# RWKV chunk algebra moved from the two diagonal 64x64 tiles of TensorE to all four

### What does this kernel compute?

```python
RW_HEAD, RW_HEADS, SEQ = 64, 8, 1024
def step(s, inp):                     # one token, all heads
    r_t, w_t, k_t, v_t, a_t, b_t = inp
    sa = jnp.einsum('nhvk,nhk->nhv', s, a_t)
    s = (s * w_t[:, :, None, :] + sa[..., None] * b_t[:, :, None, :]
         + v_t[..., None] * k_t[:, :, None, :])
    return s, jnp.einsum('nhvk,nhk->nhv', s, r_t)
s_last, y = lax.scan(step, s_prev.astype(F32), seq)
```

### What was edited?

The operands of a unit of the second head (K, V, B and the inverse's products) now lie on the half opposite to that of its chunk (`side`), and X and XT are swapped for it: `new` holds XT for the first head and X for the second, `other` the transposes. `yy` then writes to the half `far`, and `zt` of the second head reads there. For it ScalarE copies the second head's `other` to the other partition half (`x_far`) after each level. A group is now eight chunks of both heads. LA and KA are made by one product of doubled width. After the levels the inverse is applied to B (BX), KA times BX is added to K, and A and the values enter unchanged; the first values and the product of inverse with A and values (UX) are gone. The transposes of A, B, K and V are products with the identity on all four tiles, the mask of the window products moves from behind the levels into level 1, and filler projections move one level down. New masks are made on GpSimd at the start. The core of the diff:

```diff
         def unit(c, h):
 
-            return NC // 2 * h + c // 2
+            return 8 * (c // 8) + 4 * h + c % 8 // 2
...
+            def in_half(g):
+
+                for c in range(8 * g, 8 * (g + 1)):
+                    for hh in range(2):
+                        yield c, hh, unit(c, hh), c % 8 // 2, tok(c), side(c, hh)
+
+            def first_products(j, g):
+
+                pe.wait_ge(sem("prep_made"), max(made(j, "ab"), made(j, "kp")))
+                Ap = sets[j % 2][0]
+                take(2 * g, 2 * g + 1)
+                for c, hh, u, s, q, far in in_half(g):
+                    hp = half_of(hh)
+                    m = mm(in_two(by_window(2 * g + hh)[q, s, :]), Ap[hp, c, :], BK[j % 2][hp, :, c, :])
+                m.then_inc(sem("lk_done"), 1)
+                give("la_ev ka_ev", 2 * g, 2 * g + 1)
...
-                def first_values(s):
-                    pe.wait_ge(sem("ka_ev"), 2 * j + s + 1)
-                    pe.wait_ge(sem("tk_ev"), 8 * (j + 1))
-                    take(2 + s)
-                    for c, u, q in in_half(s):
-                        m = mm(by_unit(2 + s)[q, u % 8, :], KA[q, u, :], Vt[q, u, :])
-                    m.then_inc(sem("w0_done"), 1)
-                    give("w0_ev", 2 + s)
-
-                def yy(l, s):
-
-                    pe.wait_ge(sem("la_ev"), 2 * j + s + 1)
-                    pe.wait_ge(sem("x_ev"), inverse_at(j, l - 1, s))
-                    take(s)
-                    for c, u, q in in_half(s):
-                        m = mm(by_unit(s)[q, u % 8, :], LA[q, u, :], X[q, u, :])
+                    give("tk_ev", 4, 7)
+
+                def yy(l, g):
+
+                    pe.wait_ge(sem("la_ev"), 2 * j + g + 1)
+                    pe.wait_ge(sem("x_ev"), inverse_at(j, l - 1, g))
+                    take(2 * g, 2 * g + 1)
+                    for c, hh, u, s, q, far in in_half(g):
+                        m = mm(pb[2 * g + hh][far, col64(s)], LA[q, u, :], (new if hh else other)[q, u, :])
                     m.then_inc(sem("yy_done"), 1)
-                    give("yy_ev", s)
-
-                def zt(l, s):
-
-                    pe.wait_ge(sem("yy_ev"), level_at(j, l, s))
-                    take(2 + s)
-                    for c, u, q in in_half(s):
-                        m = mm(by_unit(2 + s)[q, u % 8, :], Yc[q, u, :], XT[q, u, :])
+                    give("yy_ev", 2 * g, 2 * g + 1)
+
+                def zt(l, g):
+
+                    pe.wait_ge(sem("yy_ev"), level_at(j, l, g))
+                    pe.wait_ge(sem("far_ev"), inverse_at(j, l - 1, g))
+                    take(2 * g, 2 * g + 1)
+                    for c, hh, u, s, q, far in in_half(g):
+                        out = pb[2 * g + hh][q, col64(s)]
+                        m = mm(out, x_far[far, c // 2, :], Yc[far, u, :]) if hh else mm(out, Yc[q, u, :], new[q, u, :])
                     m.then_inc(sem("zt_done"), 1)
-                    give("zt_ev", 2 + s)
-
-                pe.wait_ge(sem("prep_made"), made(j, "kp"))
-                products(j, 2, 2, "ka_done", "ka_ev")
+                    give("zt_ev", 2 * g, 2 * g + 1)
...
                 yy(1, 0)
                 yy(1, 1)
-                first_values(0)
-                first_values(1)
-                beside(j, "decay")
-                zt(1, 0)
-                zt(1, 1)
-                beside(j, "rate")
-                after_level = {2: [("norm", 0, KT)], 3: [("r", 0, 4)], 4: [("r", 4, 8), ("v0", 0, 3)]}
-                for l in range(2, LAST):
-                    for product in (yy, zt):
-                        for s in range(2):
-                            product(l, s)
-                    for fill in after_level[l]:
-                        beside(j, *fill)
...
+                zt(1, 0)
+                zt(1, 1)
+                beside(j, "decay")
+                after_level = {2: [("rate", 0, KT)], 3: [("norm", 0, KT)], 4: [("r", 0, 8), ("v0", 0, 3)]}
+                for l in range(2, LAST):
+                    for product in (yy, zt):
+                        for g in range(2):
+                            product(l, g)
+                    for fill in after_level[l]:
+                        beside(j, *fill)
...
-                for s in range(2):
-                    pe.wait_ge(sem("zt_ev"), level_at(j, LAST, 0))
-                    pe.wait_ge(sem("w0_ev"), 2 * j + s + 1)
-                    pe.wait_ge(sem("tk_ev"), 8 * j + 4)
-                    take(2 * s, 2 * s + 1)
-                    for c, u, q in in_half(s):
-                        m = mm(both_banks(2 * s)[q, u % 8, :], XT[q, u, :], WX[q, u, :])
-                    m.then_inc(sem("ux_done"), 1)
-                    give("ux_ev_d" if s else "ux_ev_a", 2 * s, 2 * s + 1)
...
+                for g in range(2):
+                    over_units(g, "bx_ev", lambda c, hh, u, q, far: x_far[far, c // 2, :] if hh else new[q, u, :], Bt, BT_AT, RL_AT, "near")
+                beside(j, "v1", 0, 4)
+                for g in range(2):
+                    pe.wait_ge(sem("bx_ev"), 2 * j + g + 1)
+                    pe.wait_ge(sem("ka_ev"), 2 * j + g + 1)
+                    over_units(g, "window_ev", lambda c, hh, u, q, far: KA[q, u, :], BX, BX_AT, Q_AT, "far")
+
+
+                every = [(c, hh, half_of(hh), unit(c, hh)) for c in range(NC) for hh in range(2)]
+                pe.wait_ge(sem("tk_ev"), 4 * j + 2)
+                take(4, 7)
+                for c, hh, hp, u in every:
+                    m = mm(pb[7 if c % 2 else 4][hp, col64(c // 2)], At[tok(c), u, :], BX[tok(c), u, :])
+                m.then_inc(sem("window_done"), 1)
+                give("window_ev", 4, 7)
...
+                pe.wait_ge(sem("tk_ev"), 4 * (j + 1))
+                pe.wait_ge(sem("window_ev"), solved_ev(j, "kb1"))
                 take(2, 3)
-                for c, hp, u in every:
-                    mm(pb[2 + c % 2][hp, col64(c // 2)], Kt[tok(c), u, :], Vt[tok(c), u, :], c < 2, False)
-                beside(j, "v1", 4, 6)
-                pe.wait_ge(sem("ux_ev_a"), j + 1)
-                for c, hp, u in every:
-                    m = mm(pb[2 + c % 2][hp, col64(c // 2)], Bt[tok(c), u, :], UX[tok(c), u, 0:64], False, False)
+                for c, hh, hp, u in every:
+                    m = mm(pb[2 + c % 2][hp, col64(c // 2)], Kt[side(c, hh), u, :], Vt[side(c, hh), u, :], c < 2, False)
                 m.then_inc(sem("window_done"), 1)
                 readers["s_ready"] = 16 * j + 15
                 give("s_ready", 2, 3)
-                take(0, 1)
-                for c, hp, u in every:
-                    m = mm(pb[c % 2][hp, col64(c // 2)], UX[tok(c), u, 64:128], Bt[tok(c), u, :])
-                m.then_inc(sem("window_done"), 1)
-                give("window_ev", 0, 1)
...
+                def moved_far(l, g):
+
+                    act.wait_ge(sem("x_ev"), inverse_at(j, l, g))
+                    x = other[:, 8 * g + 4:8 * g + 8, :]
+                    copy(x_far[64:128, 4 * g:4 * g + 4, :], x[0:64])
+                    copy(x_far[0:64, 4 * g:4 * g + 4, :], x[64:128]).then_inc(sem("far_ev"), 1)
+
+                products_out(j, 1)
                 beside(j, "k0", "k1")
-                turned_out(1, Bt, 0)
-                turned_out(2, Bt, 1)
-                if j:
-
-                    act.wait_ge(sem("rw_done"), j)
-                    act.wait_ge(sem("mixer_stored"), 64 + 16 * j)
-                turned_out(3, WX[:, :, 64:128], 0)
-                turned_out(4, WX[:, :, 64:128], 1)
-                turned_out(5, Kt, 0)
-                turned_out(6, Kt, 1)
-                turned_out(7, Vt, 0)
-                turned_out(8, Vt, 1)
+                turned_out(1, Bt)
+                turned_out(2, At)
+                moved_far(0, 0)
+                moved_far(0, 1)
...
                 beside(j, "k2")
                 for l in range(1, LAST):
-                    for s in range(2):
-                        act.wait_ge(sem("yy_done"), level_at(j, l, s))
-                        copy(Yc[:, units(s), :], by_unit(s)).then_inc(sem("yy_ev"), 1)
-                    if l == 1:
-                        first_values(0)
-                        first_values(1)
+                    for g in range(2):
+                        act.wait_ge(sem("yy_done"), level_at(j, l, g))
+                        copy(two_units(Yc, g), two_banks(g)).then_inc(sem("yy_ev"), 1)
+                    moved_far(l, 0)
+                    moved_far(l, 1)
                     beside(j, *{1: ("decay", "square"), 2: ("rate",), 3: ("exps", "norm"), 4: ("root", "r")}[l])
...
+                first_level(j, 1)
                 beside(j, "k", "kk")
                 after_level = {1: ("decay",), 2: ("rate",), 3: ("norm", "kp"), 4: ()}
                 for l in range(1, LAST):
-                    for s in range(2):
-                        dve.wait_ge(sem("zt_done"), level_at(j, l, s))
```

(174 more changed lines are left out.)

142 lines of the change are left out of this document (64 added, 78 removed).

### What did one profiled run look like?

One profiled execution on the slowest core, in us unless ns is written; L12 is line 12 of the kernel. 1 busy time (PEld: TensorE's weight loads), 2 busy tenths in 40 slices (PEclk: granted clock), 3 DMA queues, 4 the chain that ended last, 5 costly groups with the idle time before them and its releaser, 6 DMA issues.

```text
span 835.0 us, 21963 instructions; the slowest of 8 cores (826.2 to 835.0 us)
## 1 busy us (share of the span) xinstructions
PE 757.8 (91%) x9588; PEld 589.7 (71%) x9588; DVE 448.4 (54%) x1080; ACT 271.5 (33%) x562; POOL 74.5 (9%) x217
## 2 busy tenths in 40 slices
PE   5779989969789879999999999998999898999997
PEld 3246755655446447875787568767898797999996
DVE  1438827964267854974687468756234235423334
ACT  3331823130233424610562045304220203422224
POOL 7001992000000000000000000000000000100000
PEclk9869999989989979999999999999999999999998
DMA  8970312023553460002000200022725499698900
GB/s 269 300 223 2 101 54 61 1 66 110 174 176 133 147 202 12 3 3 77 7 4 2 102 7 2 2 75 66 273 90 218 130 302 322 223 287 284 307 21 31
DMA packets 69599, 101.67 MB, mean 122 GB/s; under 512 B 2944, under 2 KB 41472, under 8 KB 69504
## 3 DMA queue, kind: packets, MB, share of 16 engines
q1 hardware_dynamic: 67056, 96.88, 36.4%
q10 hardware_dynamic: 2448, 3.39, 1.3%
HBM read 98.99 MB, written 1.27 MB: 120 GB/s over the span
## 4 chain that ended last, share of the span: by engine, by line
PE 75%; DVE 10%; DMA 8%; issue 3%; ACT 3%; SPq 0%; DVEq 0%; ACTq 0%
PE ps L680 74%; DMA W<-in_w_ada 7%; DVE arena L1905 2%; PE ps L684 1%; DVE arena L2309 1%; DVE arena L1908 1%; DVE arena L2338 1%; DMA W<-in_w_in 1%; ACT arena L1491 1%; DVE Y L1905 1%; DVE Y L2155 1%; DVE xo L1908 1%; DVE arena L2316 0%; DVE arena L2360 0%; ACT L1634 0%
## 5 line engine op out<-in xcount | busy, mean ns | idle before, releaser
L680 PE MATMUL ps<-hT,W 128*128 128x134 f32 (+2 forms) x1552 | 340.9, 370 | 6.4 <-ACT Y L1634 3.6
L680 PEld LDWEIGHTS ps<-hT,W 128*128 128x128 f32 x1552 | 233.1, 193 | 72.1 <-issue 9.2
L680 PEld LDWEIGHTS ps<-arena 64*64 64x64 f32 (+3 forms) x6088 | 175.6, 133 | 87.5 <-issue 53.1
L680 PE MATMUL ps<-arena 64*64 64x64 f32 (+6 forms) x6088 | 209.3, 227 | 27.4 <-issue 13.2
L1491 ACT ACTIVATE arena<-ps 128x512 f32<-128x512 f32 (+9 forms) x188 | 85.4, 480 | 248.0 <-PE ps L680 234.8
L680 PE MATMUL ps<-hT,arena 128*128 128x134 f32 x816 | 97.4, 280 | 3.5 <-DVE hT L1905 3.3
L680 PEld LDWEIGHTS ps<-hT,arena 128*128 128x128 f32 x816 | 96.0, 192 | 4.2 <-issue 2.9
L1908 DVE SCALAR_TENSOR_TENSOR arena<-arena,PAR 128x134 f32<-128x134 f32 x88 | 31.5, 358 | 75.1 <-ACT arena L1872 72.8
L1905 DVE TENSOR_TENSOR arena<-arena 128x200 f32<-128x200 f32 (+13 forms) x86 | 40.7, 473 | 35.6 <-PE ps L680 32.2
L655 POOL COPY arena<-arena 128x4 f32<-128x4 f32 x22 | 4.1, 188 | 535.8 <-DMA arena<-in_conv_state 535.8
L680 PE MATMUL ps<-W,arena 128*32 128x512 f32 x192 | 34.5, 853 | 16.1 <-DMA W<-in_w_ada 16.1
(11 more groups left out here) (243 smaller groups left out, 670.9 us busy)
## 6 DMA issues: line engine op xcount, KB each, us to landing
W<-in_w_ada SPq DMA_DIRECT2D x12, 2048.0 KB, 9.5
W<-in_w_in SPq DMA_DIRECT2D x8, 2048.0 KB, 9.2
arena<-in_w_up SPq DMA_DIRECT2D x14, 1024.0 KB, 9.6
arena<-in_w_down SPq DMA_DIRECT2D x9, 1024.0 KB, 6.2
W<-in_w_up SPq DMA_DIRECT2D x8, 1024.0 KB, 11.5
W<-in_w_in SPq DMA_DIRECT2D x13, 512.0 KB, 7.5
arena<-in_xT ACTq DMA_DIRECT2D x4, 516.0 KB, 10.5
arena<-in_xT SPq DMA_DIRECT2D x4, 516.0 KB, 12.7
```

The costliest lines, as they stand in the source:

```text
L680: return nc.tensor.matmul(out, lhsT, rhs, start=start, stop=stop, skip_group_check=True)
```

### What were the times without the change?

| what | value |
|---|---|
| device time, median of 3 (lowest to highest) | 854.54 us (851.38 to 856.95) |
| the profiled execution: span of its slowest core, core 5 | 835.0 us |
| spans of the 8 cores | 826.2 to 835.0 us |
| mean granted TensorE clock, die 0 and die 1 | 0.965, 0.963 |
| TensorE busy (PE) | 757.8 us, 91% |
| VectorE busy (DVE) | 448.4 us, 54% |
| ScalarE busy (ACT) | 271.5 us, 33% |
| matrix products from the arena, 64x64 and other forms | 6088 instructions, 209.3 us busy |
| chain that ended last | PE 75%, DVE 10%, DMA 8% |

### Faster or slower?

The edit cost 5.1% of the run time.

The changed kernel takes 896.76 us in the median of 4 runs (894.29 to 937.82), against 855.75 us (851.38 to 876.60) for the kernel before in the same comparisons. The ratio is 1.0506, 95% interval 1.0447 to 1.0565: slower, where 864 us were forecast. By the ratio that is some 43 us; the two medians lie 41 us apart.

What follows compares the result with a forecast made beforehand. VectorE was taken to bound the first three rounds, TensorE only the fourth. 854.5 us plus 20 in three rounds minus 8 in the fourth gave 866, taken as 864 for possible ScalarE gaps; range 839 to 881 us.

Steps and rivals of the forecast that it cites:

- Four tiles nearly halve the products: Level products, solves and inverse: 128 instructions take 2.10 us instead of 3.95, some 11 us a round, if TensorE set the pace.
- In the first three rounds this buys nothing, since VectorE is full: Levels of rounds one to three: VectorE has no idle time before the next pick, so faster TensorE products save nothing.
- The levels grow by 9 to 10 us a round: First three rounds: mask in level 1 and late ScalarE work make levels 10.0, 7.2, 9.4 and 8.0 us.
- The ends of the levels give back 3 us a round: First three rounds: faster TensorE saves about 1.5 us ahead of the first level and 1.5 in the solves.
- The fourth round gives back 8 us: Last round, where TensorE sets the pace: levels fall from 5.9 to about 5.2 us; with the solves about 8 saved.
- The sum: Whole kernel: 854.5 + 20 - 8 = 866 us, taken as 864 because ScalarE may find gaps.
- The strongest rival: Follow-up theory on decay, rate and norm sums: two banks cost 8 us or more in each of three rounds; no chance given.

### Why was the prediction wrong: right direction, one term far too small and one of the wrong sign?

The main cause of the measured slowdown (ratio 1.0506) is a wait put into ScalarE's order. In levels 1 to 4 of the triangular inverse, ScalarE first waits for VectorE's second transpose and copies to the other partition half, and only then computes the sigmoids and exponentials for which VectorE's scan and, through the PSUM banks, TensorE wait. It is shown from both sides. With that work moved ahead of the copies and all else as changed, the ratio fell to 1.0134 (0.9948 to 1.0320), so that even then no gain of the four tiles is seen. With nothing but these copies, ahead of that work, added to the kernel before, the ratio rose to 1.062, while the same copies behind that work gave 1.0018, and copies of a constant ahead of it, which wait for nothing, about 1.01.

The forecast was 864 us: the 854.5 of before, 20 us more in the first three rounds, 8 less in the fourth, and about 2 off for gaps that ScalarE might find. Its steps, on the core that spans 835.0 us before and 869.5 after:

- **Four tiles nearly halve the products.** Right. 128 instructions were put at 2.10 us instead of 3.95, and took 2.30 where the inverse is applied. The saving by this, 44 us if TensorE set the pace, was added up as 11 us a round from parts that make 11.7, so 47; no later step used it. The Trainium skill, page "TensorEngine Tiling (Array Packing)", section "Key Properties", says that different tiles can load weights and multiply in parallel; the trace agrees.
- **In the first three rounds this buys nothing, since VectorE is full.** Right for levels 1 to 3, and the reason for the direction. It was not so in level 4, where VectorE waited 3.90 us for TensorE in the kernel before:

```profile
446.80 0.73 DVE L2342 COPY_PREDICATED arena<-mixer,ps 128x512 f32<-128x512 uint32 x1 [3.90 <-PE ps L680]
```

  That level did not get shorter either. Projections moved down into it, 22 instructions instead of 14 ahead of its first product, and VectorE waited 5.86 us after. With the order repaired the levels of a round still took 28.9 us, against 25.3 before: 1.5 us is the mask in level 1, where VectorE has no idle time, and about 1 us each came in levels 3 and 4. The Trainium skill, page "TensorEngine Tiling (Array Packing)", section "PSUM Bottleneck", says that tiling speeds up TensorE but not the reading of PSUM; the trace agrees, as a pick out of PSUM kept its 0.73 us.
- **The levels grow by 9 to 10 us a round.** The first step that failed: mechanism right, size too small. It was 13.5 us, 40.5 instead of 28 in three rounds. The forecast let ScalarE and VectorE come late, but left TensorE's order out. The third sum of the decay, and then that of the rate, needs the bank that the first sigmoid reads, and the next level's products stand behind it. So TensorE waited 7.1 and 3.9 us in a round, and the products after those waits ran at a granted clock of 0.50, 64 weight loads in 1.80 us. A chain of the same kind, by three banks, made the added copies alone cost 19 us a round.
- **The ends of the levels give back 3 us a round.** Near in sum, but not where it was expected. Ahead of the first pick of the first round 5.3 us went, where about 1.5 was put. From the last pick of a round to the first of the next the intervals changed by -1.4, -1.1 and +0.5 us, 1.9 shorter together. That is 7.2 us in all, against 9.
- **The fourth round gives back 8 us.** The second step that failed, in its sign. From its first pick to its first carry it took 39.9 us, 3.5 more than the 36.4 of before. Its first three levels did shorten, from 5.9 us to 5.8, 5.6 and 5.6, by 0.3 us at most where 0.7 was forecast. But filler that had stood ahead of levels came behind level 4's pick, where 44 instructions of gate products replaced 28, and here they ran slowly; from there to the last pick it took 11.3 us instead of 7.7. The two rows, before and after:

```profile
613.36 3.46 PE L680 MATMUL ps<-hT,W 128*128 128x134 f32 x28
```

```profile
645.83 1.06 PE L738 MATMUL ps<-arena 64*64 64x64 f32 x29 [0.79 <-issue]
646.82 6.51 PE L738 MATMUL ps<-hT,W 128*128 128x134 f32 x44
```

  At 3.46 us for 28, 44 would take 5.4, and they took 5.29 in the kernel with ScalarE's order repaired. So 1.1 us of the 6.5 is a slower pace: the granted clock was 0.81 over these 44 instructions and 1.00 over the 28. The repaired order did not help this round: its levels took 28.6 us there, 28.2 in the changed kernel and 25.4 before. The interval ahead of the first pick, from which the first values and part of the products had gone, did not shorten (61.9 against 61.4 us from the last pick of the round before). In it stand the transposes, 64 instructions of 1.16 us each time, waits of about 0.2 us for their banks, a stop of 1.08 us, and gate products of 8 instructions in 2.15 instead of 1.18 us. Which of these took the saving was not tried apart.
- **The sum.** In place of 20 - 8 came +40.5 us in the levels of three rounds, -1.9 between the rounds, +3.5 in the fourth round, -5.3 ahead of the first pick and -2.2 behind the fourth round's first carry: 34.5 us on this core, but for rounding. By the ratio the time grew by about 43. The slowest core of the profiled execution, core 3, spans 892.6 us. It reached its first pick 18.5 us later than core 5, at a granted clock of 0.79 between 100 and 250 us where core 5 had 0.95, a stretch that holds little of the change. What that adds to the measured time is not settled.

The strongest rival was that two instead of three PSUM banks for the sums cost the time. As the cause by itself it is out: with three banks the changed kernel still took 1.05, because VectorE frees the third bank late, and the kernel before, which has three, lost 6% by the added copies.

### What carries over to other kernels?

Before a copy that waits for another engine is put into an engine's order, list what stands behind it and who waits for that; the same copies cost 6% ahead of ScalarE's other work (its filler) and, behind it, nothing that could be measured (0.2%, interval -0.7 to 1.1). When a wait is added to a ring of three engines, follow it once round, through the banks that late readers hold, and not only to the next engine. A faster product was worth nothing in the levels where the timeline showed VectorE without idle time. When filler work is moved, add up what stands behind each level in every round; here 44 instructions instead of 28 turned the small gain of the fourth round's levels into a loss.

### What did the runs show of the hardware?

- In the second round of the changed kernel the granted clock was 0.50 right behind waits of TensorE of 7.1, 3.9 and 3.0 us, and 1.00 at 440 to 444 and 448 to 457 us between them. Over the levels it averaged 0.82 (0.81 with the copies alone added to the kernel before), against 1.00 before. With the copies alone, the same TensorE instructions of the four levels were busy for 31.3 us at 0.81 and for 24.9 us at 1.00.
- The last level works on tiles of 32 times 32. Its first product, now on four of them instead of two, took 0.75 us for its 64 instructions, where the second, still on two, took 1.20. Both took 1.20 before:

```profile
463.78 0.75 PE L738 MATMUL ps<-arena 32*32 32x32 f32 x64
...
465.82 1.20 PE L738 MATMUL ps<-arena 32*32 32x32 f32 x64
```

- Two copies of 64 partitions by 256 elements, SBUF to SBUF, took ScalarE 0.84 us, 0.42 each, where the forecast had put 0.35. Instructions on all 128 partitions took 0.37 us for 200 elements and 0.55 for 344, so half the partitions saved little.
